# One-hots of four tokens in one compare, with the weights multiplied in on another engine

## The edit

DVE makes both one-hots of a batch with one compare over 2 x 4 x 128 elements per partition and signals `equal_ready`. ACT then multiplies the weights into the A half, one token (128x128) at a time with a scale per partition, in place, and signals `hot_ready`, on which PE waits. ACT's copy of the product follows one batch behind. `BATCH` is 4, `HOTS` is 5, `KEYS` is 128.

```diff
@@ block.scalar
+                def weigh(b):
+
+                    act.wait_ge(equal_ready, b + 1)
+                    for c in range(BATCH):
+                        cell = b % BATCHES * BATCH + c
+                        last = act.activation(AB[:, b % HOTS, 0, c, :], AB[:, b % HOTS, 0, c, :], ACT.Copy,
+                                              scale=picksT[:, 2, cell:cell + 1])
+                    last.then_inc(hot_ready, 1)
+
+                def gather_up(b):
+
+                    half = b // H_BATCHES
+                    if b % H_BATCHES == 0 and half >= 2:
+                        act.wait_ge(g_stored[half % 2], 64 * (half // 2))
+                    act.wait_ge(g_summed, b + 1)
+                    cols = slice(b % H_BATCHES * BATCH, (b % H_BATCHES + 1) * BATCH)
+                    act.copy(G[:, half % 2, :, cols].rearrange("p e c -> p c e"),
+                             g_b[:, b % 2, :].rearrange("p (c e) -> p c e", c=BATCH)).then_inc(g_read, 1)
+
@@ block.scalar, the slots
                     for b in batches(r):
-                        half = b // H_BATCHES
-                        if b % H_BATCHES == 0 and half >= 2:
-                            act.wait_ge(g_stored[half % 2], 64 * (half // 2))
-                        act.wait_ge(g_summed, b + 1)
-                        cols = slice(b % H_BATCHES * BATCH, (b % H_BATCHES + 1) * BATCH)
-                        act.copy(G[:, half % 2, :, cols].rearrange("p e c -> p c e"),
-                                 g_b[:, b % 2, :].rearrange("p (c e) -> p c e", c=BATCH)).then_inc(g_read, 1)
+                        weigh(b)
+                        if b != batches(r)[0]:
+                            gather_up(b - 1)
+                    if len(batches(r)):
+                        gather_up(batches(r)[-1])
 
@@ block.vector, the slots
-                        dve.tensor_tensor(AB[:, b % HOTS, 1, :, :],
-                                          iota[:, :].unsqueeze(1).broadcast_to([P, BATCH, KEYS]),
-                                          picksT[:, 1, cells].unsqueeze(2).broadcast_to([P, BATCH, KEYS]),
-                                          ALU.is_equal)
-                        for c in range(BATCH):
-                            cell = b % BATCHES * BATCH + c
-                            last = dve.tensor_scalar(AB[:, b % HOTS, 0, c, :], iota[:, :], picksT[:, 0, cell:cell + 1],
-                                                     picksT[:, 2, cell:cell + 1], ALU.is_equal, ALU.mult)
-                        last.then_inc(hot_ready, 1)
+                        dve.tensor_tensor(AB[:, b % HOTS, :, :, :],
+                                          iota[:, :].unsqueeze(1).unsqueeze(1).broadcast_to([P, 2, BATCH, KEYS]),
+                                          picksT[:, 0:2, cells].unsqueeze(3).broadcast_to([P, 2, BATCH, KEYS]),
+                                          ALU.is_equal).then_inc(equal_ready, 1)
```

More of the change, by code:

```diff
@@ L2104, in peer_routes @@
         (consts_in, wq_in, wq_rest_in, turned, hT_ready, q_summed, q_ready, s_summed, s_ready, keys_done, best_ready,
-         ex_ready, picked, p_turned, pT_ready, hot_ready, g_summed, g_read, own) = (s.sem(n) for n in (
+         ex_ready, picked, p_turned, pT_ready, equal_ready, hot_ready, g_summed, g_read, own) = (s.sem(n) for n in (
              "consts_in wq_in wq_rest_in turned hT_ready q_summed q_ready s_summed s_ready keys_done best_ready "
-             "ex_ready picked p_turned pT_ready hot_ready g_summed g_read own").split())
+             "ex_ready picked p_turned pT_ready equal_ready hot_ready g_summed g_read own").split())
         g_stored = [s.sem(f"g_stored{n}") for n in range(2)]
```

## What the kernel has to compute

```python
def peer(h, lp):
    ...
    q = (xt @ lp['peer_wq']).reshape(M, PEER_HEADS, 2, PEER_QHALF).astype(jnp.float32)
    s = jnp.einsum('mhpd,hpnd->mhpn', q, lp['peer_keys'].astype(jnp.float32))
    s1, i1 = lax.top_k(s[:, :, 0], PEER_TOPK)
    s2, i2 = lax.top_k(s[:, :, 1], PEER_TOPK)
    ...
    top, j = lax.top_k(cand, PEER_TOPK)
    idx = jnp.take_along_axis(cidx, j, axis=-1).reshape(M, PEER_HEADS * PEER_TOPK)
    wts = jax.nn.softmax(top, axis=-1).reshape(M, PEER_HEADS * PEER_TOPK)
```

## Where the time went without the edit

| what | value |
| --- | --- |
| device time, median of 3 runs (range) | 4772.19 us (4771.72 to 4783.43) |
| span of the profiled execution | 4776.2 us |
| PE busy | 4286.4 us (90%) |
| DVE busy | 3177.8 us (67%) |
| ACT busy | 1128.1 us (24%) |
| POOL busy | 1537.2 us (32%) |

### One profiled run, no edit

One profiled execution on the slowest core, in us unless ns is written; L12 is line 12 of the kernel. 1 busy time (PEld: TensorE's weight loads), 2 busy tenths in 40 slices (PEclk: granted clock), 3 DMA queues, 4 the chain that ended last, 5 costly groups with the idle time before them and its releaser, 6 DMA issues. The chain is left out here.

```text
span 4776.2 us, 80485 instructions
## 1 busy us (share of the span) xinstructions
PE 4286.4 (90%) x30920; PEld 2952.6 (62%) x30920; DVE 3177.8 (67%) x6832; ACT 1128.1 (24%) x2257; POOL 1537.2 (32%) x1284
## 2 busy tenths in 40 slices
PE   6999999885888888899688968999999999999990
PEld 5999999564778778564588853444444444444440
DVE  4232322454566665112399886999999999999998
ACT  2000000343554554115234340111110111111111
POOL 0000000000222121000000005777777777777776
PEclk9999999667999999999899989999999999999995
DMA  5432223221210110412313239999999999999998
GB/s 206 162 114 98 89 96 124 89 83 70 81 32 27 41 32 13 164 65 73 134 57 94 60 111 377 398 413 399 399 419 414 396 406 419 403 396 419 409 382 315
DMA packets 350540, 1012.30 MB, mean 212 GB/s; under 512 B 39084, under 2 KB 122988, under 8 KB 344696
## 3 DMA queue, kind: packets, MB, share of 16 engines
q0 software_dynamic: 156672, 570.49, 30.0%
q1 hardware_dynamic: 193528, 437.24, 25.1%
HBM read 903.69 MB, written 103.92 MB: 211 GB/s over the span
## 5 line engine op out<-in xcount | busy, mean ns | idle before, releaser
L2512 POOL DMA_INDIRECT peer_ring<-in_peer_u,peer_idx x544 | 680.2, 1250 | 1284.0 <-DVE peer_idx L2620 995.5
L2745 PE MATMUL peer_s_b<-dense_hT_d,peer_ut 128*128 128x512 f32 x2048 | 901.2, 593 | 25.0 <-DMA peer_ut<-in_peer_ut 25.0
L2518 POOL DMA_INDIRECT peer_ring<-in_peer_v,peer_idx x544 | 700.0, 1287 | 192.1 <-issue 159.1
L2745 PEld LDWEIGHTS peer_s_b<-dense_hT_d,peer_ut 128*128 128x128 f32 x2048 | 389.8, 190 | 515.7 <-issue 490.5
L2635 DVE SCALAR_TENSOR_TENSOR peer_acc<-peer_ring,peer_coef,peer_acc 128x1024 f32<-128x1024 f32 x534 | 661.4, 1280 | 1.0
L1568 POOL TENSOR_TENSOR rw_An<-rw_abT,rwc_rw_join 128x256 f32<-128x256 f32 x160 | 134.6, 848 | 1620.8 <-DVE rw_abT L1481 1281.9
L2676 DVE CUSTOM_DVE_ANT_0 peer_ring<-peer_ring,peer_h 128x1024 f32<-128x1024 f32 x544 | 648.9, 1210 | 3.6 <-DMA peer_ring<-in_peer_u,peer_idx 2.3
L57 PE MATMUL proj_acc<-proj_hT_high,proj_w_low 128*128 128x352 f32 x1584 | 513.8, 324 | 16.6 <-DVEq L403 16.6
L58 PE MATMUL proj_acc<-proj_hT_low,proj_w_high 128*128 128x352 f32 x1584 | 508.6, 321 | 0.0
L59 PE MATMUL proj_acc<-proj_hT_high,proj_w_high 128*128 128x352 f32 x1584 | 508.3, 321 | 0.0
L2765 PE MATMUL peer_v_b<-peer_vt,peer_mix 128*128 128x512 f32 x1024 | 462.1, 594 | 5.0 <-DVE peer_acc_d L2592 5.0
(11 more groups left out here) (436 smaller groups left out, 6892.5 us busy)
## 6 DMA issues: line engine op xcount, KB each, us to landing
peer_ut<-in_peer_ut SPq DMA_DIRECT2D x128, 512.0 KB, 11.3
peer_vt<-in_peer_v SPq DMA_DIRECT2D x128, 512.0 KB, 12.3
pT<-proj_o SPq DMA_DIRECT2D x66, 528.0 KB, 3.0
front_w<-in_w_in SPq DMA_DIRECT2D x66, 512.0 KB, 3.9
G<-route_G SPq DMA_DIRECT2D x32, 1024.0 KB, 9.3
peer_gt<-G SPq DMA_DIRECT2D x64, 512.0 KB, 12.8
ahead_room<-in_w_ada SPq DMA_DIRECT2D x16, 1024.0 KB, 6.2
peer_ring<-in_peer_u,peer_idx POOLq DMA_INDIRECT x544, 10.5
```

The lines of the kernel that those rows point to most:

```text
L2512: pool.indirect_dma_start(out=ring[:, k, :], out_offset=None, in_=t["peer_u"], in_offset=bass.IndirectOffsetOnAxis(ap=idx[U % 2][:, k:k + ...
L2518: pool.indirect_dma_start(out=ring[:, k, :], out_offset=None, in_=t["peer_v"], in_offset=bass.IndirectOffsetOnAxis(ap=idx[U % 2][:, k:k + ...
L2745: last = pe.matmul(s_b[:, n % 2, :], ut[:, n % UT, k, :], hT_d[:, k, :], start=(k == 0), stop=(k == KD - 1))
```

## On the chip

Slower: a run takes 1.7% more time than it did.

The kernel after takes 4860.16 us (median of 4, 4853.07 to 4864.67) against 4775.41 us for the kernel before (median of 4, timed beside it). The measured ratio is 1.0166 with a 95% interval of 1.0154 to 1.0179: slower by about 79 us. (The two medians by themselves lie 85 us apart, the spans of the two profiled executions 75 us.)

A forecast was written before the change was run, and what follows sets the result against it. Before, DVE bounds two-route slots and PE three-route slots; after, ACT's late weights hold PE. Losses of 21, 24 and 10 us sum to 55 us, giving 4827 us, range 4795 to 4866 us.

The forecast's parts named there:

- its mechanism: Routing stage: ACT stands between compare and product, begins the weights late, and PE starts its next routes after the last product.
- DVE no longer limits: Routing stage, per batch: DVE's 1.63 us become one compare of about 1.25 us, saving 0.38 us.
- The other side of the prediction: Multiplications pipeline on ACT at 0.12 us, products overlap copies; 0.38 us saved in 92 batches, about 4745 us; faster: 0.04.
- Four 128x128 multiplications at 0.9 us: ACT, per batch: the four weight multiplications were estimated at 0.9 us together, 1.95 us of work with the copy.
- Hold of PE in a slot, 7.9 us: PE, per slot's batches after the change: 0.7 + 4 x 0.9 + 2 x 1.05 + 0.3 + 1.2 = 7.9 us.
- What it was compared with: PE's hold per slot before the change: 6.5 us with two routes, about 4.9 us with three.
- The term of 24 us: Three-route slots: 8 slots lose 3.0 us each, 24 us together.
- The two-route slots: Slots with two routes: 15 slots lose 1.4 us each, 21 us together.
- The last 32 batches: Batches with nothing beside them: ACT's 1.95 us replaces 1.63 us, adding 32 x 0.32 = 10 us.

## Looking back

### Why the prediction was right, and where its terms were off

The prediction was slower by 55 us, 4827 us with 4795 to 4866 as its range; the measured time is 4860 us, slower by 79 us. Its direction and its mechanism were right, its sum too small by about 24 us. That the time still fell inside the range, 6 us below its upper end, is in part luck: two errors in the time that the batches hold PE partly cancel.

The routing stage goes slot by slot. In a slot PE first computes two or three routes (queries and scores) and then the products of four batches; the time from the end of its routes to the start of its next ones is called its hold here.

**The main cause: the multiplication on ACT now stands between DVE's compare and PE's product, late in ACT's program.** ACT comes to it only after the routes' copies and the exponential, and PE, which also works in order, can't begin its next routes until the last product is done. In one slot with three routes the batches hold PE 4.14 us before and 8.43 us after. Without the multiplication (G then without weights) the kernel takes 4738 us instead of 4860. With the same 512 multiplications, those of 60 of the 128 batches moved ahead between ACT's route copies, it takes 4811 us, and the hold in that slot is 4.15 us again.

**"DVE no longer limits": right.** The compare lasted 1.22 us and the next began after 1.14 us (1.25 assumed) in place of 1.63 us per batch. But the saving bought nothing that shows: with DVE's small compares, 1.39 us a batch, and the multiplication on ACT the kernel takes 4865 us, the same as the kernel after within the intervals, and in the kernel after PE idles 118.7 us for ACT's multiplication while ACT idles 3.3 us for DVE's compare. The other side of the prediction, about 4745 us if the multiplication cost next to nothing (its own 92 x 0.38 = 35 us gives 4737), is close to what the kernel without it took (4738 us): the saving is real, and it was ACT that took it.

**"Four 128x128 multiplications at 0.9 us": too little.** They took 1.26 us. The prediction scaled from a 128x256 copy whose successor starts 0.27 us later; but a multiplication with a scale per partition lasts 0.39 us and eight of them take 2.43 us, so one starts some 0.29 us after another, (2.43 - 0.39) / 7. With half the elements of that copy it was no quicker; what the operand adds and what is fixed, no run parts. The Trainium skill ("ScalarE: Activation LUTs", section "What ACT_TABLE_LOAD costs") gives 280 ns plus 0.833 ns per element for one whose bias is a per-partition operand (186 ns, and some 93 ns for each such operand), and 93 ns of overlap between successors. Taken over to a per-partition scale, that is an estimate of 387 ns each, mostly fixed cost, and 294 ns apart, with which the trace's 389 ns median and 0.29 us agree.

**Hold of PE in a slot, 7.9 us: nearly right, by two errors that partly cancel.** It was 8.4 us in slots of two routes and of three where the clock did not fall. The multiplications were longer, but ACT's copies and multiplications overlap: a copy of 1.04 us and 1.26 us of multiplication recur every 2.00 us, not every 2.30.

**What it was compared with: wrong for three-route slots.** There the prediction put PE's hold before at about 4.9 us and doesn't say from what (four times 1.16 would be 4.6). It was 4.14 us, because the products of two successive batches run on without a break (16 matmul instructions in 1.95 us), and only one wait of 0.33 us lies between the pairs. So the loss per three-route slot without other work is 4.3 us, not 3.0. The term of 24 us measured 31.1 us in the eight three-route slots (in the two slots after them a loss of 4.1 us and a gain of 4.1 us cancel).

**The two-route slots: 21 us forecast for 15 slots, 33.4 us measured (13 slots in the trace, 2.57 us each instead of 1.4).** Most of the miss is the hold: over these slots it was 6.3 us before on average, not 6.5, and 8.4 us after at full clock, not 7.9, which makes 2.1 us. Nearly all the rest is the clock, for which the prediction had no term. In seven of the 13 slots PE's granted clock, 1.00 before, was 0.90 or 0.91 on average over the slot; in one of them, of 18.1 us, queries that take 3.74 us took 4.94. With products of no use put into PE's waits the clock stayed at 1.00 in 12 of the 13 slots and they took 5.3 us less, 218.8 us; 2.2 us per slot remain.

**The last 32 batches: 10 us forecast, about 13.4 us measured (13.8 with the four batches before them, which stand in the same stretch).** Here ACT alone sets the pace. A batch took 2.00 us, and about every fifth 2.2 us, against 1.63 before; the forecast had 1.95. Why every fifth takes longer stays open.

The three measured terms sum to 33.4 + 31.1 + 13.8 = 78.3 us, and the ratio gives 79 us. What stays open is how far the two-route slots could come back: with multiplications moved ahead, two of four batches were still multiplied late there, PE was held up where a new tile is transposed, and 13.3 us stayed, all of it in slots with a granted clock of 0.84 to 0.90.

### What to carry to other kernels

Work taken off a busy engine isn't gained when it is put between two engines that were a direct pair: ask at which point of the third engine's program it will run, and what the consumer can't start until then. An engine that is 24% busy on average can be the wrong place, because its idle time lies where the data isn't ready or its program stands at another wait. Cost small instructions by the pace of the same kind and size, not by halving a larger one; and where the weighting can't be hidden, test the order before the amount, since here a change of order alone, half done, was worth 49 us.

### What the runs showed of the hardware

- PE's clock can fall with waits that are short one by one. In a slot of the kernel after, from 2465.7 us, PE waited 1.93, 1.03 and 0.83 us within 9 us, and then ran the 32 matmul instructions of a route's queries in 4.94 us instead of 3.74; the granted clock of the slot was 0.91, a mean of its two levels, 2.4 and 1.2 GHz. With 11 small products of no use put into those waits it was 1.00. The waits alone don't decide it: in another slot, from 2604.97 us, the same three waits stood before queries at full pace, with a granted clock of 1.00, and no run shows what parts the two. The Trainium skill ("TensorE: Matmul & The Clock Gate", section "What's actually happening") says that the default state is throttled and that activity releases it; the runs with and without the products agree.
- On DVE the compare's cost grew with its elements: one of 128x1024 with both operands broadcast took 1.22 us, against 0.68 us for 128x512. On ACT a 128x128 multiplication with a scale per partition took 0.39 us and a 128x256 copy without one 0.37 us; the two differ in more than their elements.
- A 128x128 compare on DVE with one per-partition scalar lasted 281 ns (median, the kernel with small compares on DVE and the multiplication on ACT); with the weight as a second such scalar, as in the kernel before, 337 ns.
